# Delta rule: the queries' sums, inverse roots and scaling placed behind the keys' SiLU, with both norms next to each other

### Which function is being tuned?

```python
def causal_conv_silu(x, w):            # depthwise, 4 taps
    ...
    return jax.nn.silu(y)

def l2_norm(x):
    xf = x.astype(jnp.float32)
    return xf * lax.rsqrt(jnp.sum(xf * xf, axis=-1, keepdims=True) + RMS_EPS)

def gated_deltanet(h, w_in, w_conv, a_log, dt_bias, w_norm, w_out):
    ...
    qkv = causal_conv_silu(qkv, w_conv)
    q, k, v = jnp.split(qkv, [GDN_QK_DIM, 2 * GDN_QK_DIM], axis=-1)
    q = l2_norm(q.reshape(b, t, GDN_QK_HEADS, GDN_HEAD_DIM)) * (GDN_HEAD_DIM ** -0.5)
    k = l2_norm(k.reshape(b, t, GDN_QK_HEADS, GDN_HEAD_DIM))
    ...
    o = chunk_gated_delta_rule(q, k, v, g, beta)
```

### Which lines change?

For the queries (n = 0) only the squares stay at their place behind the projection. Their sums, inverse roots and scaling move behind the projection of the keys (n = 1). In steps behind the keys' projection:

| | queries before | queries after | keys before | keys after |
|---|---|---|---|---|
| SiLU and squares | -7 | -7 | 8 | 8 |
| sums | 3 | 10 | 18 | 12 |
| inverse roots | 5 | 12 | 20 | 14 |
| scaling | 7 | 14 | 22 | 18 |

```diff
                             if n < 2:
-                                late = 3 * (n == 0)
-                                after(8 + late, lambda p=p, n=n: l2_squares(p, n))
-                                after(18 + late, lambda p=p, n=n: [sums_now(("l2", p, n, hf)) for hf in range(2)])
-                                after(20 + late, lambda p=p, n=n: [do("rms_inv", ("l2", p, n, hf)) for hf in range(2)])
-                                after(22 + late, lambda p=p, n=n: l2_scale(p, n))
+                                after(8 + 3 * (n == 0), lambda p=p, n=n: l2_squares(p, n))
+                                if n == 1:
+                                    for m in range(2):
+                                        at = 10 + 2 * m
+                                        after(at, lambda p=p, m=m: [sums_now(("l2", p, m, hf)) for hf in range(2)])
+                                        after(at + 2, lambda p=p, m=m: [do("rms_inv", ("l2", p, m, hf)) for hf in range(2)])
+                                        after(at + 4 + 2 * m, lambda p=p, m=m: l2_scale(p, m))
                             else:
                                 after(8, lambda p=p, n=n: silu_v(p, n))
```

### What does the profiler show before the change?

The page is one execution under the profiler, slowest core; times in us unless marked ns, Lnnn a source line. Parts: engine busy times, 40 slices in busy tenths (PEclk is TensorE's granted clock), DMA queues, the critical chain, the costliest instruction groups (busy, mean ns, idle before and its releaser), DMA issues. The chain is left out here.

```text
span 3784.6 us, 56145 instructions
## 1 busy us (share of the span) xinstructions
PE 3556.2 (94%) x22389; PEld 3248.6 (86%) x22389; DVE 2403.0 (63%) x4760; ACT 1594.9 (42%) x2949; POOL 714.7 (19%) x586
## 2 busy tenths in 40 slices
PE   8999999999999999999879899998899999989999
PEld 6777878999898999999778788887799999977888
DVE  6664349997768888888766677665643433455342
ACT  5555334337863333333444444443432335454231
POOL 0000004775443333333111111111000001110000
PEclk9999999999999999999889999998999999999999
DMA  3122224777889898999221222221232212212231
GB/s 123 62 67 73 89 84 136 243 238 245 266 291 342 312 354 314 339 325 339 91 75 53 63 66 65 63 61 34 69 95 90 90 46 66 64 56 79 94 100 67
DMA packets 232580, 541.98 MB, mean 143 GB/s; under 512 B 18792, under 2 KB 120936, under 8 KB 232320
## 3 DMA queue, kind: packets, MB, share of 16 engines
q1 hardware_dynamic: 128848, 355.38, 28.7%
q0 software_dynamic: 37440, 136.33, 10.1%
q10 hardware_dynamic: 66032, 46.68, 3.9%
HBM read 492.08 MB, written 46.25 MB: 142 GB/s over the span
## 5 line engine op out<-in xcount | busy, mean ns | idle before, releaser
L108 PE MATMUL bank<-Xh,wh 128*128 128x384 f32 (+3 forms) x3424 | 1166.3, 341 | 43.9 <-DVE Xl L135 21.5
L108 PE MATMUL bank<-Xl,wh 128*128 128x384 f32 (+3 forms) x3424 | 1110.9, 324 | 0.0
L108 PE MATMUL bank<-Xh,wl 128*128 128x384 f32 (+3 forms) x3424 | 1110.8, 324 | 0.0
L129 ACT ACTIVATE wh<-raw 128x1024 fp32r<-128x1024 f32 (+1 forms) x632 | 587.9, 953 | 656.2 <-PE bank L108 566.9
L135 DVE TENSOR_TENSOR wl<-raw,wh 128x1024 fp32r<-128x1024 f32 (+1 forms) x539 | 576.7, 1088 | 408.0 <-ACT wh L129 404.2
L108 PEld LDWEIGHTS bank<-Xh,wh 128*128 128x128 f32 x3424 | 659.8, 193 | 122.0 <-issue 67.9
L108 PEld LDWEIGHTS bank<-Xh,wl 128*128 128x128 f32 x3424 | 658.4, 192 | 29.5
L108 PEld LDWEIGHTS bank<-Xl,wh 128*128 128x128 f32 x3424 | 660.0, 193 | 26.7 <-issue 0.8
L135 DVE TENSOR_TENSOR H<-H,bank 128x272 f32<-128x272 f32 (+3 forms) x379 | 181.6, 483 | 332.3 <-PE bank L108 330.7
L108 PE MATMUL bank<-aah,wh 128*128 128x384 f32 x1024 | 349.7, 341 | 16.3 <-DVE wl L135 13.4
L108 PE MATMUL bank<-aal,wh 128*128 128x384 f32 x1024 | 346.7, 339 | 0.0
(11 more groups left out here) (351 smaller groups left out, 5713.4 us busy)
## 6 DMA issues: line engine op xcount, KB each, us to landing
raw<-in_u SPq DMA_DIRECT2D x128, 512.0 KB, 4.2
raw<-in_v SPq DMA_DIRECT2D x128, 512.0 KB, 5.2
raw<-in_up SPq DMA_DIRECT2D x64, 512.0 KB, 3.6
raw<-in_down SPq DMA_DIRECT2D x64, 512.0 KB, 3.5
scratch<-gb ACTq DMA_DIRECT2D x12, 2048.0 KB, 11.2
gj<-scratch SPq DMA_DIRECT2D x32, 768.0 KB, 8.3
raw<-in_w_gdn SPq DMA_DIRECT2D x48, 512.0 KB, 3.6
raw<-in_w_att SPq DMA_DIRECT2D x36, 512.0 KB, 3.5
```

The source lines that it names most:

```text
L108: return Issued(self, self.q and self.q.matmul(out, l, r, start=start, stop=stop), 1)
L129: return Issued(self, self.q.activation(out, in_, func, **kw), 1)
```

### How fast was the old version?

| | us |
|---|---|
| median of 3 runs | 3788.64 (3784.46 to 3790.86) |
| the profiled execution | 3786.46, its span 3784.6 |
| TensorE busy, whole span | 3556.2 (94%) |
| VectorE, ScalarE, GpSimd busy, whole span | 2403.0, 1594.9, 714.7 |
| TensorE, VectorE, ScalarE busy in 2160 to 2240 us | 71.54, 57.92, 37.38 of 80 |

### Did it help?

The kernel needs nearly the same time, 0.17% more.

| | changed kernel | kernel before |
|---|---|---|
| median, 20 runs each | 3796.34 us (3787.85 to 3801.79) | 3789.68 us (3784.46 to 3796.26) |
| ratio | 1.0017, 95% interval 1.0010 to 1.0024 | |
| span of the profiled execution | 3795.4 us | 3784.6 us |
| ScalarE busy, whole span | 1575.8 us | 1594.9 us |
| TensorE busy, whole span | 3565.9 us | 3556.2 us |

The change costs 6.7 us by the medians (0.0017 x 3790 = 6.4 us by the ratio). The forecast was a gain of 5.6 us.

The account below looks back on a forecast made before the run. The prediction took TensorE's in-order stream to bound the delta rule stage. A gain of 8.4 us less 2.8 us for the keys' sum left 5.6 us gained: 3783 us forecast, range 3773 to 3793.

Parts of the forecast that it names:

- TensorE bounds the stage and only what shortens its waits moves the end: Delta rule stage: TensorE, in order, is busy 71.54 of 80 us from 2160 on; ScalarE only 37 us.
- Two table loads fewer per pair, 20.5 us of ScalarE: ScalarE, per pair of heads: grouping SiLUs and inverse roots drops two 1.28 us loads, 20.5 us, mostly off the critical path.
- The gain of 8.4 us: TensorE in the scan: a third of 16.7 us waiting for `rc` plus half of 5.7 us of weight loads return.
- Half of the weight loads' wait behind the roots' tile, 2.8 us, comes back: TensorE's weight loads behind the inverse roots' tile: half of their 5.7 us wait was expected back.
- The keys' sum comes close to their squares, 2.8 us: TensorE's keys' sum, issued at 2107.1 us against squares ending 2107.5: a 0.35 us wait in 8 pairs, 2.8 us lost.
- The counter-case: Keys' convolution, not the table load, sets the squares: TensorE waits 2 us or more per pair, 3800 us; slower overall 0.16.

### Why was the prediction wrong?

**The main cause.** The change puts the scaling of the keys, 0.77 us of VectorE, ahead of the scan's state update in VectorE's in-order queue, where it had stood behind it; TensorE's next product of the scan waits for that update. With the keys' scaling alone put back to its old distance and everything else of the change kept, the kernel took 3783.4 us against 3788.7 of the kernel before on the same chip (0.9986, 0.9977 to 0.9995), while the whole change measured 1.0017 (1.0010 to 1.0024) the first time and 1.0008 (0.9998 to 1.0018) the second. So that one place is worth some 0.22% to 0.31% of the time, 8 to 12 us, each give or take some 0.12%, an estimate from the intervals. In the traces TensorE's wait for the update is 1.28 to 1.30 us in each of five turns with the keys' scaling put back; with the whole change it is 1.97 to 2.00 us in eight of ten turns of two profiles and 1.49 and 1.50 us in the other two. In mean span times granted clock, which takes out the time that the clock withheld, the whole change is at 3682.2 and 3683.4 us and the kernel with the keys' scaling put back at 3675.6 us, 6.6 and 7.8 us lower. By this measure every kernel with the keys' scaling ahead of the update lies at 3682.2 us or more and every one with it behind, the kernel before among them, at 3678.7 us or less.

**TensorE bounds the stage and only what shortens its waits moves the end.** The runs bear out the first half: ScalarE's busy time fell by 19.1 us and the time rose. Beside the waits the granted clock moves the end as well: the queries' part of the change alone measured 3792.9 us with a mean clock of 0.9703, against 3787.8 us with 0.9714 for the kernel before.

**Two table loads fewer per pair, 20.5 us of ScalarE.** Nearly right: 14 loads fewer and not 16, 18.0 us. In the Trainium skill, "ScalarE: Activation LUTs", section "What ACT_TABLE_LOAD costs", a switch of sets is 1283 ns for the load and about 1380 ns for a drain, 2.66 us in all; 14 switches would then free some 37 us, an estimate from that page. This case's trace agrees with the 1283 ns only: in the kernel before a copy that starts at 2104.44 us and takes 0.26 us is followed by a load at 2104.72, and the SiLU behind the load starts at 2106.01, so nothing of the size of a drain is between them; the measurement decides.

**The gain of 8.4 us, as ScalarE and VectorE would be less crowded in the middle of the scan.** This is the step that failed. The prediction wanted a third (5.5 us) of TensorE's wait for the scan's `rc` back (VectorE's tile at the head of each step of the scan, ahead of ScalarE's copy `vn` and VectorE's update of the state `st`); that wait fell by 8.9 us, from 16.7 to 7.8. But it moved and did not go: the wait for the state's update rose from 7.6 to 12.6 us and that for `vn` from 5.4 to 10.0 us in the same stretch. All waits of TensorE's matmuls in the stretch add up to 76.9 us before and to 81.2 and 76.6 us in two profiles of the changed kernel, so nothing of the 8.4 us came. The sum looked at what leaves the place where TensorE waited (the queries' roots and scaling) and not at what it is moved in front of. In the turn from 2264 us of the changed kernel VectorE took 8.1 us from the update of `rc` to that of `st`, with 1.71 us of standing for the queries' roots and 3.0 us of scalings in it, and 5.5 us in the same turn before. Of the 3.0 us, the queries' part is 2.24 us where it was 1.17 us, since at its new place it meets a multiply of GpSimd: its larger instruction took 1.55 us in place of 0.68 us and ended 0.55 us behind GpSimd's. The Trainium skill, "SBUF — State Buffer", section "SBUF: two separate sides", says that VectorE with two inputs in SBUF and a GpSimd instruction that reads SBUF share a pair of ports under an exclusive lock, which the one that starts first holds for its whole instruction. The traces agree, with these 1.55 us, and with two turns of the changed kernel's second profile in which VectorE's instruction took 0.68 us and GpSimd's took 1.55 and 1.54 us in place of 1.0 us.

**Half of the weight loads' wait behind the roots' tile, 2.8 us, comes back.** Wrong: it went from 5.7 to 5.5 us. The saved loads with the queries' delay were worth nothing measurable: with only the queries moved, 13 loads saved and the keys as before, the kernel took 1.0009 (1.0000 to 1.0018) of the time before. In the changed kernel ScalarE spent much of the time on standing: its waits for VectorE's convolutions ahead of the values' SiLU rose from 12.5 to 40.3 us and ahead of the keys' SiLU, where they had been 1.4 us, to 19.5 us.

**The keys' sum comes close to their squares, 2.8 us.** In the changed kernel TensorE does not wait for the keys' squares; this term was 0. It waits 0.6 to 1.0 us in each of four turns (3.5 us) for a PSUM bank that VectorE's substitution still held when the queries' sum was issued, a wait that the prediction did not have. The count of steps was off too: a projection is 16 steps and not 18. So the queries' work before the change stood at -5, 5, 7 and 9 steps behind the keys' projection, and not at the -7, 3, 5 and 7 of the table ahead of the prediction, and the queries' squares stand at -5 after it too. The two sums stood 13 steps apart and not 15, 0.8 us each and not 0.7, and by this the keys' sum comes some 4.8 us earlier, not 4.2. With only the keys moved TensorE does wait for the squares, 0.96 us in a turn, and that kernel took 1.0010 (1.0000 to 1.0020).

**The counter-case, 3800 us, by a wait of 2 us in each pair.** Its direction was the measured one, and its time was near the first measured one (3796.3 us) by luck, as its wait was another: the convolution did come to hold up the keys' SiLU, by 1.55 us in the turn from 2264 us, but TensorE did not wait for the squares behind it; its 2 us stood before the product that needs the scan's state.

**What stays open.** The changed kernel measured 6.7 us over before the first time and 3.7 us the second. The mean granted clock of its runs was 0.9706 and 0.9719, and the span times that clock 3682.2 and 3683.4 us, so the clock accounts for the difference of the two. Whether the change moves the clock as well isn't settled: with only the queries moved and the keys' scaling left behind the update the kernel still took 1.0009 (1.0000 to 1.0018) of the time before, and only span times clock (3677.7 us) puts it level with the kernel before. In the changed kernel's first profile 5.1 us of the 10.8 us over before lie in the stretch behind the last keys, with a clock of 0.88 in place of 0.92 and the same waits. The 0.7 us by which the wait for the update is shorter with the keys' scaling put back makes 3.5 us in five turns. The rest of the 8 to 12 us is not seen in the traces: all waits of TensorE's matmuls from 1880 to 2520 us add up to 76.6 us in the one profile with the keys' scaling put back, and to 81.2 and 76.6 us in the two of the changed kernel. From GpSimd's first copy of keys to its last one these three took 620.6, 633.1 and 628.0 us, and the kernel before 630.1 us.

What the meeting with GpSimd's multiply costs the whole kernel was not run by itself. Where it happened not to lengthen the queries' scaling, TensorE's wait for the update was 1.49 and 1.50 us and not 1.97 to 1.99 us (two of five turns of the changed kernel's second profile), and 0.81 us and not 0.95 us (one of five turns with both scalings later). It may be a second part of the loss, of up to 0.5 us in a turn.

### What carries over to other kernels?

Batching ScalarE's functions saved 14 table loads, 18.0 us of ScalarE, and no time here. Expect such a saving to pay only where ScalarE's queue ends a wait of the bounding engine; price the saving by that wait, not by the loads' durations. When work is moved in a program with one fixed order per engine, list for each engine what it now stands in front of, above all the short updates of a serial chain: 0.77 us ahead of such an update cost TensorE some 0.7 us in each of five turns, on an engine that was busy for 58 of 80 us. Free the moved inputs early and do the work on them late: early sums and roots with the keys' scaling late made the two fastest kernels here (0.9986 and 0.9987 of the time before). Once the clock's part is taken out, neither is clearly ahead of the kernel before (3675.6 against 3677.3 us, 3678.7 against 3678.3 us).

### What did the runs show of the hardware?

- The granted clock alone moves equal kernels: 35 runs of the kernel before lay between 3781.01 and 3800.3 us with clocks of 0.969 to 0.974, and the longer spans had the lower clocks (correlation -0.76). Span times granted clock told kernels apart more sharply than the spans did: 3678.7 us and less for all with the keys' scaling behind the update, 3682.2 us and more for all with it ahead.
- VectorE and GpSimd hold each other up. The scaling of 128x512 took 0.68 us by itself, and 1.55 us in five turns of the changed kernel's first profile where it met GpSimd's multiply of the queries; in eight profiles with 16 such scalings each no length lay between 0.69 and 1.54 us. In two turns of the second profile VectorE's instruction kept its 0.68 us and the multiply took 1.55 and 1.54 us in place of 1.0 us. Two lengths and nothing between them fit a wait for the other's whole instruction, and not a slower rate for both.
- VectorE takes its queue in order even where it stands: 1.71 us idle for one operand, with a transpose behind it whose input was there. When that transpose was ordered ahead of it, it ran in the gap and 1.23 us of idle time were left.
